# A decoder step in one kernel: its attention phase reordered in chunks of one bank

## The edit

The order of the attention phase is rewritten.

- A unit is cut into chunks of one PSUM bank: two heads of 256 keys or four heads of 128 keys. There are 152 chunks: 40 half-width ones and 112 full ones. Scores, exponentials and the split parts have two buffers each, and the scores run two chunks ahead.
- TensorE's order in a chunk is: transposes, scores of the chunk after next, transposes of gated rows and keys where due, the sums, and then the steps of the gate or output product.
- The scores come negated and scaled from the rotary table, so that the minimum found by DVE is the bias of the exponential directly.
- The gate is (tanh(z/2) + 1) * z/2 with the halving folded into the weights, in place of z / (1 + exp(-z)) with a reciprocal.
- The inverse root is exp(-0.5 * ln(mean)) with one step of refinement, in place of a square root and a reciprocal.
- Of the merge of the three groups, POOL weighs the first, and DVE adds the other two head by head with a fused multiply-add.
- Parts to be stored rotate through four buffers in place of two; gate steps are spread with 4.0, 2.25 and 3.0 steps a chunk in the three groups.

```diff
+    CHUNKS = [(a, n, x) for a in range(TILES) for n in range(KVH) for x in range(2 if full(a) else 1)]
...
+    PACE = {2: 4.0, 1: 2.25, 0: 3.0}
...
-        score = ps("score", [P, QPK, 2 * P])
+        score = [ps(f"score{b}", [P, BANK]) for b in range(2)]
...
         @block.tensor
...
-            for e in range(UNITS):
-                a, n = divmod(e, 2)
-                if n == 0 and merged_in(a) is not None and merged_in(a) >= 1:
-                    pe.wait_ge(s_gtlo, 2 * merged_in(a))
-                turn_probs(e)
-                if e + 1 < UNITS:
-                    scores(e + 1)
-                if n == 0 and a + 2 < TILES:
+            scores(1)
+            for c in range(NCH):
+                a, i = place(c)
+                j = out_job(a)
+                turn_probs(c)
+                if c + 2 < NCH:
+                    scores(c + 2)
+                if j is not None and i < 2:
+                    turn_gated(j, i)
+                if i == 0 and a + 2 < TILES:
                     turn_keys(a + 2)
-                values(e)
-                if a < Z_JOBS:
-                    gate_product(a, range(4 * n, 4 * n + 4))
-                j = out_after(a)
+                values(c)
+                for z, k in gate_steps[c]:
+                    gate_step(z, k)
                 if j is not None:
-                    out_product(j, n, range(0, 6))
-                if n == 1 and merged_in(a) is not None:
-                    turn_gated(merged_in(a))
-                if j is not None:
-                    out_product(j, n, range(6, KT))
+                    out_product(j, i // 2, range(4 * (i % 2), 4 * (i % 2) + 4))
...
+            def values(c):
...
+                pe.wait_ge(s_lo, turned("probs", c))
...
         @block.scalar
...
+            for c in range(NCH):
...
+                if c >= 1 and ended(c - 1) is not None:
+                    copy_low(ended(c - 1))
+                probs_hi(c)
...
+                if c + 1 < NCH:
+                    exponentials(c + 1)
...
-                nc.scalar.activation(gate_exp[0:n, :], wide[z % 2][0:n, :], ACT.Exp, scale=-1.0).then_inc(s_zexp, 1)
+                nc.scalar.activation(gate_tanh[z % 2][0:n, :], wide[z % 2][0:n, :], ACT.Tanh).then_inc(s_ztanh, 1)
...
-                nc.scalar.activation(stat[0:n, 1:2], stat[0:n, 0:1], ACT.Sqrt, scale=1.0 / D,
-                                     bias=eps[0:n, :]).then_inc(s_root, 1)
+                nc.scalar.activation(stat[0:n, 1:2], stat[0:n, 0:1], ACT.Ln, scale=1.0 / D,
+                                     bias=eps[0:n, :]).then_inc(s_log, 1)
+                act.wait_ge(s_log, j + 1)
+                nc.scalar.activation(stat[0:n, 2:3], stat[0:n, 1:2], ACT.Exp, scale=-0.5).then_inc(s_root, 1)
...
         @block.vector
...
+            for c in range(NCH):
+                a, i = place(c)
+                j, t = out_job(a), merged_in(a)
+                if i == 1 and t is not None:
+                    coefficients(t)
+                if c >= 1 and ended(c - 1) is not None:
+                    add_sums(ended(c - 1))
+                probs_lo(c)
+                if j is not None and i < 2:
+                    gated_lo(j, i)
+                if i == 0 and a + 2 < TILES:
+                    keys_lo(a + 2)
+                if c + 2 < NCH:
+                    least(c + 2)
+                if i == 0 and t is not None:
+                    merge_bias(t)
+                if c - 2 in gate_end:
+                    gate(gate_end[c - 2])
+                for half, k in split_in.get(c, ()):
+                    weights_lo(half, k)
+                if i == 1 and out_job(a - 1) is not None:
+                    rstd(out_job(a - 1))
+                    normalise(out_job(a - 1))
+                if i == 2 and t is not None:
+                    merge(t, 1)
+                    merge(t, 2)
+                if i == 3 and t is not None:
+                    gated(t)
...
-                nc.vector.reciprocal(e[0:n, :], e[0:n, :]).then_inc(s_zinv, 1)
...
+                nc.vector.scalar_tensor_tensor(out=gate_out[z % 2][0:n, :], in0=gate_tanh[z % 2][0:n, :], scalar=1.0,
+                                               in1=wide[z % 2][0:n, :], op0=ALU.add, op1=ALU.mult)\
+                  .then_inc(s_zout, 1)
...
+                for h in range(HEADS):
+                    cols = slice(h * HD, (h + 1) * HD)
+                    last = nc.vector.scalar_tensor_tensor(out=parts[b][:, 0, cols], in0=parts[b][:, g, cols],
+                                                          scalar=coef[:, 2, g, h:h + 1], in1=parts[b][:, 0, cols],
+                                                          op0=ALU.mult, op1=ALU.add)
...
+    columns *= np.float32(-SCALE)
```

More of the change, by code:

```diff
@@ L1666, in rows, with place, ended, out_job @@
         return slice(first, first + (P - 1) * step + 1, step)
+    CHUNKS = [(a, n, x) for a in range(TILES) for n in range(KVH) for x in range(2 if full(a) else 1)]
+    NCH = len(CHUNKS)
+    first_chunk = {a: min(c for c in range(NCH) if CHUNKS[c][0] == a) for a in range(TILES)}
+    last_chunk = {a: max(c for c in range(NCH) if CHUNKS[c][0] == a) for a in range(TILES)}
+    def place(c):
+        a = CHUNKS[c][0]
+        return a, c - first_chunk[a]
+    def ended(c):
+        a, n, x = CHUNKS[c]
+        return 2 * a + n if c + 1 == NCH or CHUNKS[c + 1][0:2] != (a, n) else None
+    def out_job(a):
+        j = a - LAST - 2
+        return j if 0 <= j < IN_LOOP else None
+    def merged_in(a):
+        t = a - LAST - 1
+        return t if t >= 0 else None
+    PACE = {2: 4.0, 1: 2.25, 0: 3.0}
+    Z_STEPS = [(z, k) for z in range(Z_JOBS) for k in range(KT)]
+    gate_steps, gate_end, owed, taken = {}, {}, 0.0, 0
+    for c in range(NCH):
+        owed += PACE[group(CHUNKS[c][0])]
+        upto = min(len(Z_STEPS), max(taken, int(owed)))
+        gate_steps[c] = Z_STEPS[taken:upto]
+        for z, k in gate_steps[c]:
+            if k == KT - 1:
+                gate_end[c] = z
+        taken = upto
+    GATE_LAST = max(gate_end)
+    HALF_SPLIT = min(c for c in gate_end if gate_end[c] >= NT)
+    split_in = {HALF_SPLIT + 2 + 2 * k: [(0, k)] for k in range(KT)}
+    for x in range(KT // 2):
+        split_in[GATE_LAST + 1 + x] = [(1, 2 * x), (1, 2 * x + 1)]
+    TURNS = [("keys", 0), ("keys", 1)]
+    for c in range(NCH):
+        a, i = place(c)
+        TURNS.append(("probs", c))
+        if out_job(a) is not None and i < 2:
+            TURNS.append(("gated", out_job(a), i))
+        if i == 0 and a + 2 < TILES:
+            TURNS.append(("keys", a + 2))
+    TURNS += [("gated", j, x) for j in range(IN_LOOP, OUT_JOBS) for x in range(2)]
+    turn_of = {what: n for n, what in enumerate(TURNS)}
     def z_tile(z):
@@ L1780, in attention_phase, with part, turned, bank @@
         block = ctx.enter_context(nc.Block())
[L1782 to L1794, removed]
+        def part(a):
+            return parts[a % 2][:, a % RING // 2, :] if a < LAST else parts[a % 2][:, 0, :]
+        def turned(*what):
+            return turn_of[what] + 1
+        def bank(*what):
+            return tps[turn_of[what] % 2]
         @block.sync
@@ L1825, in store_part @@
                 sp.wait_ge(s_part, 2 * a + 2)
-                sp.dma_start(partials[group(a)][rows(a), :], parts[a % 2][:, 0, :]).then_inc(s_partstore[a % 2], 16)
+                sp.dma_start(partials[group(a)][rows(a), :], part(a)).then_inc(s_partstore[a % RING], 16)
             def load_weights(half, k):
@@ L1837, in load_groups @@
                 b = t % 2
-                if t >= 2 and t < NT:
-                    sp.wait_ge(s_weigh2, 3 * (t - 2) + 3)
                 if t < 2:
[L1841 to L1845, removed]
+                    for x in range(RING):
+                        sp.wait_ge(s_partstore[x], 16 * LAST // RING)
+                else:
+                    sp.wait_ge(s_merge, 2 * (t - 2) + 2)
+                for g in (1, 2):
+                    sp.dma_start(parts[b][:, g, :], partials[g][t * P:(t + 1) * P, :]).then_inc(s_g[b], 16)
             def load_gate(j):
@@ L1873, in _ @@
             load_tile(2)
-            load_tile(3)
             sp.dma_start(post_gain[:], norm_post.partition_broadcast(P)).then_inc(s_gain, 16)
[L1876 to L1884, removed]
+            for k in range(RAW):
+                load_weights(0, k)
@@ L1886, in _ @@
                     load_groups(1)
-                    load_gate(0)
                     load_h(0)
                     load_h(1)
[L1890 to L1893, removed]
+                if c - 1 in gate_end and gate_end[c - 1] + 2 < Z_JOBS:
+                    load_rows(gate_end[c - 1] + 2)
+                if c - 2 in gate_end:
+                    store_gate(gate_end[c - 2])
@@ L1902, in _ @@
[L1902 to L1914, removed]
+            sp.wait_ge(s_gated, NT - 1)
@@ L1915, in _ @@
+            sp.dma_start(parts[0][0:NS, 1, 0:D], o_sample).then_inc(s_g[0], 16)
```

(172 more changed lines are left out.)

402 lines of the change are left out of this document (158 added, 244 removed).

## The computation

```python
s = jnp.einsum('brnqkgd,brnjkd->brnkgqj', qs, ks) * SCALE
s = jnp.where(mask[:, None, None], s, -jnp.inf)
lse = jax.nn.logsumexp(s, axis=-1)
p = jnp.exp(s - lse[..., None])
o = jnp.einsum('brnkgqj,brnjkd->brnqkgd', p, vs)
...
alpha = jax.nn.softmax(lses, axis=0)          # over the three dilation groups
o = jnp.sum(alpha[..., None] * outs, axis=0)
...
return (o * jax.nn.silu(z)) @ w_out           # then RMSNorm, added to the residual
```

## Where the time went without the edit

| what | value |
|---|---|
| median of three runs | 2814.55 us |
| profiled execution: own time / span | 2816.55 / 2814.8 us |
| attention phase, from its first load to the end | 1923 to 2815 us |
| 1954 to 2230 us: PE / DVE / ACT / POOL busy | 252.4 / 218.3 / 161.5 / 96.1 of 276 us |
| 2230 to 2490 us: PE / DVE / ACT / POOL busy | 233.1 / 207.8 / 151.6 / 89.3 of 260 us |
| 2490 to 2770 us: PE / DVE / ACT / POOL busy | 246.9 / 220.3 / 166.5 / 122.5 of 280 us |
| 2770 to 2815 us: PE / DVE / ACT / POOL busy | 30.6 / 17.7 / 9.1 / 13.1 of 45 us |
| granted clock in these four | 1.00, 0.96, 0.99, 0.90 |
| DVE reciprocal of a gate, 128x512, 34 times | 3342 ns each |
| ACT table loads at the square root and at the exponential after it | 14 and 12, 1283 ns each |
| two tiles of the last group, from one merge exponential to the next | 24.4 and 25.5 us |
| one step of a gate or output product (three passes of 512) | 0.70 us |
| twelve score passes of a unit: 256 wide / 128 wide | 1.44 / 1.37 us |
| sixteen sum passes of a 256 wide unit | 1.86 us |

### Its profile

The page is one execution under the profiler, slowest core; times in us unless marked ns, Lnnn a source line. Parts: engine busy times, 40 slices in busy tenths (PEclk is TensorE's granted clock), DMA queues, the critical chain, the costliest instruction groups (busy, mean ns, idle before and its releaser), DMA issues. The chain is left out here.

```text
span 2814.8 us, 38189 instructions
## 1 busy us (share of the span) xinstructions
PE 2613.9 (93%) x14140; PEld 2381.3 (85%) x14140; DVE 1291.2 (46%) x2821; ACT 876.7 (31%) x2025; POOL 638.7 (23%) x440
## 2 busy tenths in 40 slices
PE   6999999999999799999999999957899999788887
PEld 5999999999987577788999999956777888677775
DVE  7311111111344242112335554413878877878775
ACT  6211111111255431110000000023556666465663
POOL 1010101101012211111222222202333333344443
PEclk9999999999999899999999999956999999899999
DMA  4232323223455454942645545363666556344332
GB/s 153 91 104 74 111 90 105 87 93 126 158 176 180 136 174 147 287 137 74 138 107 119 121 111 130 87 184 138 208 204 206 190 178 199 127 147 138 133 115 75
DMA packets 303428, 391.11 MB, mean 139 GB/s; under 512 B 79261, under 2 KB 228405, under 8 KB 301770
## 3 DMA queue, kind: packets, MB, share of 16 engines
q1 hardware_dynamic: 297114, 345.55, 40.7%
q10 hardware_dynamic: 6192, 44.01, 4.8%
HBM read 269.84 MB, written 163.68 MB: 154 GB/s over the span
## 5 line engine op out<-in xcount | busy, mean ns | idle before, releaser
L280 PE MATMUL a_pair<-a_ht_hi,a_w_hi 128*128 128x412 f32 (+1 forms) x1280 | 449.0, 351 | 2.0 <-DVE a_ht_lo L449 2.0
L281 PE MATMUL a_pair<-a_ht_lo,a_w_hi 128*128 128x412 f32 (+1 forms) x1280 | 448.1, 350 | 0.0
L282 PE MATMUL a_pair<-a_ht_hi,a_w_lo 128*128 128x412 f32 (+1 forms) x1280 | 448.1, 350 | 0.0
L1118 PE MATMUL p_pair<-p_ht_hi,p_q_hi 128*128 128x416 f32 (+1 forms) x960 | 335.7, 350 | 0.0
L1119 PE MATMUL p_pair<-p_ht_lo,p_q_hi 128*128 128x416 f32 (+1 forms) x960 | 335.5, 350 | 0.0
L1120 PE MATMUL p_pair<-p_ht_hi,p_q_lo 128*128 128x416 f32 (+1 forms) x960 | 334.3, 348 | 0.0
L280 PEld LDWEIGHTS a_pair<-a_ht_hi,a_w_hi 128*128 128x128 f32 x1280 | 241.5, 189 | 3.0 <-DVE a_ht_lo L449 2.4
L281 PEld LDWEIGHTS a_pair<-a_ht_lo,a_w_hi 128*128 128x128 f32 x1280 | 241.5, 189 | 1.0
L282 PEld LDWEIGHTS a_pair<-a_ht_hi,a_w_lo 128*128 128x128 f32 x1280 | 241.3, 189 | 0.6
L1302 POOL TENSOR_TENSOR p_q_out<-p_q_out,p_turned 128x416 f32<-128x416 f32 (+1 forms) x120 | 139.5, 1179 | 399.7 <-DVE p_turned L1249 326.6
L1247 DVE TENSOR_TENSOR p_q_out<-p_pair,p_table 128x416 f32<-128x416 f32 (+1 forms) x120 | 93.0, 775 | 294.1 <-PE p_pair L1120 165.7
(11 more groups left out here) (224 smaller groups left out, 5421.6 us busy)
## 6 DMA issues: line engine op xcount, KB each, us to landing
out_cache_kv_g_sample<-cache_kv_g ACTq DMA_DIRECT2D x72, 410.0 KB, 3.6
p_table<-rope_columns SPq DMA_DIRECT2D x60, 416.0 KB, 3.2
scratch_q_tiles<-p_q_out SPq DMA_DIRECT2D x48, 512.0 KB, 5.9
g_q_raw<-scratch_q_tiles SPq DMA_DIRECT2D x48, 512.0 KB
scratch_partial<-g_parts SPq DMA_DIRECT2D x32, 520.0 KB, 7.0
g_parts<-scratch_partial SPq DMA_DIRECT2D x32, 520.0 KB, 4.5
a_w_raw<-a_w_in SPq DMA_DIRECT2D x32, 512.0 KB, 5.2
g_rows_hi<-scratch_ht_tiles SPq DMA_DIRECT2D x32, 512.0 KB, 4.7
```

The source lines that it names most:

```text
L280: nc.tensor.matmul(out, hi, ht_hi[:, k, cols], start=(k == 0), stop=False)
L281: nc.tensor.matmul(out, hi, ht_lo[:, k, cols], start=False, stop=False)
L282: last = nc.tensor.matmul(out, lo, ht_hi[:, k, cols], start=False, stop=(k == KT - 1))
L1118: nc.tensor.matmul(out, hi, ht_hi[:, k, cols], start=(k == 0), stop=False)
```

## Expected

TensorE, busy nine tenths of the attention phase, sets the pace. Gains of 13 (first group), 10 (last) and 4 (tail) against losses of 28 (second group) and 10 (late work) give +11 on 2814.6: 2826 us, range 2796 to 2850.

## Timing with the edit

The kernel now needs 3.8% more time.

The changed kernel takes 2922.52 us (median of 4 runs, 2918.97 to 2925.55) against 2816.07 us for the kernel before, measured beside it: a ratio of 1.0375 (95% interval 1.0359 to 1.0392), 106 us more.

A forecast was written before the change was run, and what follows sets the result against it.

The forecast's parts named there:

- late work of DVE and ACT: Attention phase: DVE and ACT finishing late was priced as a cost of 10 us in the sum by group.
- The bare chain: Every chunk: sums start 2.15 us after the transposes; full chunks wait 1.0 us, half-width 0.4; 108 us in all.
- The first two groups: First two groups of the attention phase: the first gains 13 us (no reciprocal), the well-covered second loses 28.
- The 10 us forecast for the group: Last group: a tile goes from 24.9 us (two measured) to 24.2, a gain of 10 us over its tiles.
- "the square root's table loads": ACT in the attention phase: these loads were listed as removed, helping DVE turn up less late; no separate size.
- What the tail would give back: Tail after the last group: 4 us gained through the missing table loads.
- One reading: Loop of the kernel before: TensorE was said to idle for about 100 us.

## Looking back

### Why the prediction was wrong

The prediction was 2826 us (2796 to 2850), slower with a chance of 0.56; the measured time is 2922.5 us. The direction was right and the size was not: +11 us were forecast and +106 us came. The direction, too, hung on the term that was mis-sized: 10 of the 11 us were for late work of DVE and ACT, and with that work cut out the changed kernel took the time of the kernel before (2822.6 against 2822.8 us on one chip).

- **The bare chain was right.** Sums were to start 2.15 us after the chunk's transposes, so that a full chunk waits 1.0 us. The trace has 2.11 us, and 0.79 us as the profile counts the wait (matmul ends are modelled there). The forecast priced this chain at 108 us over all chunks. With half of the merge and both of the root's table loads cut out, so that DVE and ACT are on time, putting the steps ahead of the sums brought the kernel from 2822.6 to 2722.3 us, 100 us. In that same state, with the sums right behind the transposes, a tile of the last group took 24.07 us; 24.2 was forecast.
- **The first two groups were right in size.** A gain of 13 us was forecast for the missing reciprocal and 16.7 us came, though no run shows that all of it is the reciprocal's. A loss of 28 us was forecast in the second group: 29.5 us measured, and with the steps ahead of the sums this group took 49.8 us less.
- **The step that failed is "late work of DVE and ACT costs 10".** It cost 100 us. The late work is two blocks: DVE's merge of the three groups, and the root of a norm on ACT with its table loads. With half of the heads left out of the merge and plain copies in place of the root's logarithm and exponential, and nothing else altered, the changed kernel fell from 2922.5 to 2822.6 us. The last group and the tail behind it, forecast to gain 14 us before late work, lost 91.6 us. With the two blocks cut the group gained 3 us and the tail 4. The 10 us forecast for the group came from two tiles of 24.9 us before; the mean of nine is 24.6.
- **First part of that miss: the merge.** The forecast has no row or price for it. Sixteen fused operations of 128 columns took 7.03 us in one block; the chunk is some 5.9 us long. The next chunk's subtraction stands behind the block in DVE's queue, and TensorE waited 3.08 us in each tile. Cutting the merge to half its heads brought this wait to 0.87 us and the kernel down by 41 us.
- **Second part: "the square root's table loads" were counted as removed.** They were not: the logarithm and the exponential that took their place load one table each, 34 loads of 1283 ns, where the kernel before has 14 and 12. Both now stand ahead of the high part of a tile's second chunk, for which TensorE then waited 2.92 us. In the kernel before only the square root's load stood right ahead of a high part, that of the tile's second unit, and ACT was done 0.9 us before it. With plain copies in place of the logarithm and the exponential, and so without the loads, the wait was 0.26 us and the kernel 46 us faster.
- **Third part: the clock.** It was left out of the sum. Behind one of these 3 us waits TensorE did 5.3 us of work at 1.2 GHz, and a pass took 427 ns in place of 234. In the last group the busy time for the same products is 35 us longer (364.5 us against 329.4) and the granted clock 0.91 in place of 0.96. With both blocks cut in this way the busy time was 335.8 us and the clock 0.99, so some 29 of the 35 us went with the blocks, and the waits of under 1 us do not bring the clock down.
- **What the tail would give back** (4 us, through missing table loads) did not come either: it is 3 us longer than before, 55 against 52 us, with the table loads still in it. With plain copies in their place it took 50.4 us, so this term, too, failed by the loads that stayed.
- **One reading was off.** TensorE was said to idle for about 100 us in the loop before; the three groups have 84 us, and 98 with the tail. No term of the sum uses it.

The main cause of the measured outcome is the place of the sums: right behind the transposes they have 0.7 us of other work to cover a chain of 2.1 us, and nothing at all to cover a helper that comes late. With the steps of gate and output products put ahead of the sums in every chunk but two of a tile in the last group, and all else as changed, the kernel took 2802.6 us, 120 us less than the changed kernel and 0.7% below the kernel before. The second cause, nearly as large and nearly additive, is the two late blocks, DVE's merge and ACT's root, worth 100 us in the changed order and 80 us in the other. The forecast had priced the first cause and not the second, so the second is what it missed. Not tried: the same order in those two chunks, whose steps need gated rows turned in the same chunk, and the late blocks moved rather than cut.

The Trainium skill, page "ScalarE: Activation LUTs", section "Table sets: the hidden batching unit", says that a logarithm followed by an exponential needs one load, since one set holds both. This trace disagrees: it has a load before each of the two, 17 and 17. The measurement decides. Why the two did not share a load was not looked into.

The merge is longer than its own work. In one tile of the changed kernel the merge runs from 2575.27 to 2582.3 us, and POOL subtracts the low part of the queries from 2575.84 us for 2.56 us. The merge's own busy time there, by stretch (DVE busy, instructions that touch the stretch, clock, DMA share, GB/s):

```profile
2575.27:2575.90 0.63, 0.63 (x3) 1.00 0.00 0
2575.90:2578.50 2.60, 2.60 (x3) 1.00 0.02 6
2578.50:2582.30 3.80, 3.77 (x13) 1.00 0.01 2
```

While POOL is at work DVE starts hardly one operation in 2.6 us; afterwards thirteen take 3.8 us, 0.29 us each. The Trainium skill, page "SBUF — State Buffer", section "SBUF: two separate sides", describes it: a DVE operation with two SBUF inputs and a GpSimd operation that reads SBUF share one pair of ports under an exclusive lock, and whoever comes second waits for the whole instruction. The trace agrees: the longest of these operations lasts 2.5 us, where the median of all is 0.35. Near the end, where no queries are left to split, the same trace has a whole merge with no POOL operation beside it:

```profile
2827.02 4.41 DVE L2341 SCALAR_TENSOR_TENSOR g_parts<-g_parts,g_coef 128x128 f32<-128x128 f32 x16
2831.59 0.69 DVE L2275 TENSOR_TENSOR g_pt_lo<-g_tps,g_pt_hi 128x512 fp32r<-128x512 f32 x1 [0.16 <-ACT g_pt_hi L2135]
...
2832.34 0.39 PE L2014 MATMUL g_sums<-g_v,g_pt_hi 128*128 128x256 f32 x1 [0.71 <-DVE g_pt_lo L2275]
```

The same sixteen operations take 4.41 us, and TensorE's wait behind them is 0.71 us in place of 3.08. So about 2.6 of the 7.0 us are POOL's, which is also why half of the operations took 4.8 us and not 3.5 when only they were kept, and these 2.6 us are what makes the merge late. Keeping that subtraction of POOL out of the merge's chunk would, as an estimate from these rows, take away most of the 41 us that halving the merge gave, with no work left out; no run tries it.

### What to carry to other kernels

Before a consumer is moved right behind its producer's chain, add up what is left between them, and then add for each helper engine the longest block that can stand in its queue ahead of the chain: a queue that is idle for over a third of the time (DVE in the last group) still answers 3 us late if one block in it is 7 us long. Price such a block with what runs beside it: the same sixteen operations took 4.4 us alone and 7.0 us beside one of POOL. Cover for a chain is worth more than its bare length, since it also hides lateness; put the work that depends on nothing (here the steps of other products) between the transposes and the sums. Count a table load as removed only when the trace shows none, and give waits of several microseconds on TensorE a surcharge for the clock behind them.

### What the runs showed of the hardware

- With the merge halved and the root's table loads gone the granted clock was 0.99 in the last group, with a wait of 0.3 to 0.9 us in nearly every chunk; its one stretch at 0.50 lies at a single stall of 5.7 us. In the changed kernel it fell to 0.50 from 2673.7 to 2680.5 us, beginning in a wait of 3.08 us. Not each such wait brought it down: tiles with both 3 us waits took 28.7 us in some cases and over 34 us in others.
- The logarithm and the exponential of one root loaded a table each, 1283 ns a load.
- In the first two groups, with the steps put ahead of the sums, the same products kept TensorE busy for 388.2 us in place of 410.7 at the same granted clock, besides the 38 us of idle time that went.
- Sixteen fused multiply-adds of 128 columns on DVE took 4.4 us by themselves and 7.0 us beside a POOL subtraction of 2.56 us; the three operations of 1024 columns that they replace took 1.2 us each when undisturbed.
